# Layer C's first h loaded at the attention's end into shared SBUF, and half of the last projection of two tiles in FP32 inside layer C's last units

### What does this kernel compute?

```python
def c_mixer(x, rms_g, w_in, conv_w, conv_b, dt_bias, a_log, d_skip, g_y, w_out, S0, conv_state):
    h = rms_norm(x, rms_g)
    z, xbc, dt = _split(h @ w_in, SPLIT_C)
    xbc, new_conv = causal_conv(xbc, conv_state, conv_w, conv_b)
    xs, Bm, Cm = _split(silu(xbc), (D_INNER_C, G_C * N_C, G_C * N_C))
    dt = softplus(dt + dt_bias)
    y, S = ssd_scan(xs, Bm, Cm, dt, -exp(a_log), S0)
    y = (y + d_skip * xs) * silu(z)
    y = rms_norm(y, g_y)            # in 4 groups of 512 channels
    return x + y @ w_out, S, new_conv
```

### What was edited?

**The first h.** One SBUF tensor `first_h`, allocated outside all phases, takes the place of h buffers and some others of the two attention phases, and is layer C's first h buffer. Window attention's SP list loads the h of tiles 0, 1 and 2 into it at its `end`, before the last tile's own stores and behind waits for the tensors that lay there, and for tile 15's stores. Layer C's SP list no longer has these loads, and in its PE list the three slots come before the state's transposes.

**Half a projection ahead.** Column half 0 of the last projection for tiles 1 and 0 is computed by PE in plain FP32 (16 matmuls each instead of 48) in units 15 and 16 and in `end`, with raw w_out and with y, loaded by SP in unit 14 and multiplied by `g_y` by POOL. w_out's second half is loaded in unit 15. The last projection takes the weight halves in the other order, and runs tiles 0 and 1 with half 1 only; the sums for half 0 wait in PSUM.

```diff
@@ program: shared SBUF @@
+        first_h = two_views(nc, ctx, "first_h_raw", "first_h", [P, 2 * KT * (DEC + 2 * P)])
...
@@ layer_swa, SP @@
             def end(x):
                 store_h1(Tile(x.t - 1))
                 store_dt(Tile(x.t - 1))
+                sp.wait_ge(s["qtr_full"], NT)
+                sp.wait_ge(s["sc_added"], 4 * NT)
+                sp.wait_ge(s["hT_out"], 32 * (NT - 1))
+                for t, col, R in ((0, 0, DEC), (1, DEC, P), (2, DEC + P, P)):
+                    for dst, src in zip(c["first_h"], (d["h1h"], d["h1l"])):
+                        sp.dma_start(dst[:, :, col:col + R].bitcast(F32), src[t]...[:, :, 0:R]).then_inc(c["h_in0"], 16)
                 store_x1(x)
...
@@ layer_c, SP @@
             def start(first):
                 first_state(0)
-                load_pair(1, 0, True)
                 load_ac(first, None)
...
+                if g + 1 == GC and isinstance(t, int) and t == NT - 3:
+                    sp.wait_ge(s["z_full"], NT * g + NT - 2)
+                    sp.wait_ge(s["uj_full"], 3 * (16 * GC - 2))
+                    sp.wait_ge(s["y_out"], 16 * (NT * g + 2))
+                    for i, R, y, _ in ahead:
+                        sp.dma_start(y[:, :, :], d["yT"][i][:, :, 0:R]).then_inc(s["ahead_in"], 16)
+                if g + 1 == GC and isinstance(t, int) and t == NT - 2:
+                    sp.wait_ge(s["z_full"], NT * GC)
+                    sp.wait_ge(s["uj_full"], 48 * GC)
+                    sp.dma_start(wc1, a["w_out_c"][0]...[:, :, N:DM]).then_inc(c["wc1_in"], 16)
@@ layer_c, POOL @@
                         ins.then_inc(s["pool_chain"], 1)
+                        i, R, y, _ = ahead[odd]
+                        pool.wait_ge(s["ahead_in"], 32)
+                        nc.gpsimd.tensor_tensor(y, y, bc(c["vec"][:, V_GY:V_GY + K], R), ALU.mult).then_inc(s["ahead_scaled"], 1)
@@ layer_c, PE @@
+            def output_ahead(n, lo, hi):
+                i, R, y, bank = ahead[n]
+                if lo == 0:
+                    pe.wait_ge(s["ahead_scaled"], n + 1)
+                    pe.wait_ge(c["wc_in"], 16)
+                    pe.wait_ge(s["uj_made"], 48 * GC)
+                for k in range(lo, hi):
+                    ins = M(bank[0:R, :], y[:, k, :], wc[:, k, :], start=(k == 0), stop=(k == K - 1))
+                if hi == K:
+                    ins.then_inc(s["ahead_full"], 1)
             def start(first):
-                first_state(0)
                 h = Half(0, 0, 0, True, 0)
                 channels(h, None, 0)
                 channels(h, None, 1)
+                first_state(0)
                 gate(first, None)
...
                     channels(two, nxt if cur.sample else cur, 0)
+                if nxt is not None and alone(cur):
+                    output_ahead(0, 0, 6)
...
+                if nxt is None:
+                    output_ahead(0, 6, K)
                 if alone(cur):
...
             def end(last):
+                output_ahead(1, 0, 8)
                 pe.wait_ge(s["srow_made"], 2 * GC)
                 turned(last)
+                output_ahead(1, 8, K)
+                pe.wait_ge(s["ahead_full"], 2)
@@ project_c @@
-        B_SUM = (psum[0:2], psum[2:4])
+        B_SUM = ((psum[1], psum[2]), (psum[0], psum[3]))
...
-                sp.dma_start(raw[1], a["w_out_c"][0]...[:, :, N:DM]).then_inc(s["wc1_in"], 16)
...
@@ project_c, DVE (ACT alike, with y_high) @@
-            def start(x, n):
-                for n in range(2):
+            def start(x, after):
+                for n in (1, 0):
                     for k in range(K):
-                        if n == 0 and k == 3:
+                        if n == 1 and k == 2:
                             low(x)
+                        if n == 0 and k == 0:
+                            low(after)
...
             def step(x, n, m):
-                low(n)
+                if not x.sample:
+                    low(n)
                 sums(x)
@@ project_c, PE @@
             def both(x):
                 pe.wait_ge(s["y_low"], x.t + 1)
+                if x.fixed and x.t < 2:
+                    columns(x, 1).then_inc(s["sum_full"], 2)
+                    if x.t == 1:
+                        pe.wait_ge(s["w_low"], 2 * K)
+                    return
                 for n in range(2):
-                    columns(x, n)
+                    columns(x, n).then_inc(s["sum_full"], 1)
```

More of the change, by code:

```diff
@@ L167, in program @@
         d["yT"] = nc.dram_tensor("yT", [NT, P, DI // P, P], F32).ap()
-        for n in "wc_in wx_in wz_in0 wz_in1 x_high x_low".split():
+        for n in "wc_in wc1_in wx_in wz_in0 wz_in1 x_high x_low".split():
             c[n] = nc.alloc_semaphore(f"c_{n}")
@@ L334, in layer_gla @@
         xn = spare[:, n_a:n_a + DM]
-        hh = [sb(f"hT_high{i}", [P, KT, P], F32R) for i in range(2)]
-        hl = [sb(f"hT_low{i}", [P, KT, P], F32R) for i in range(2)]
+        h4 = [w["first_h"][1][:, i * DM:(i + 1) * DM].rearrange("p (k r) -> p k r", k=KT) for i in range(4)]
+        hh, hl = h4[0:2], h4[2:4]
         qk = spare[:, n_a + DM:n_a + DM + 512]
@@ L346, in layer_gla @@
         ekd = sb("ekd", [P, 2, P])
-        qz = sb("qz", [P, HA, P])
+        qz = w["first_h"][0][:, 4 * DM:4 * DM + HA * P].rearrange("p (h r) -> p h r", h=HA)
         kd = sb("kd", [P, 2, P])
@@ L878, in sb @@
             return ctx.enter_context(nc.sbuf_tensor(name, shape, dtype))
-        bias = sb("bias", [P, HB, 2 * P])
+        shared, shared_r = w["first_h"]
+        bias = shared[:, 2 * DM:4 * DM].rearrange("p (h k) -> p h k", h=HB)
         wdt = sb("wdt", [P, KT, HC])
@@ L885, in layer_swa @@
         raw = w["raw_b"]
-        hh, hl = sb("h0T_high", [P, KT, P], F32R), sb("h0T_low", [P, KT, P], F32R)
+        hh, hl = [shared_r[:, i * DM:(i + 1) * DM].rearrange("p (k r) -> p k r", k=KT) for i in range(2)]
         oh, ol = sb("oT_high", [P, KT, P], F32R), sb("oT_low", [P, KT, P], F32R)
@@ L894, in layer_swa @@
         zb = [sb(f"zb{i}", [P, HB * HD]) for i in range(2)]
-        qn = sb("qn", [P, HB * HD])
+        qn = shared[:, 4 * DM:4 * DM + HB * HD]
         qT = sb("qT", [P, HB // 2, P])
@@ L1697, in layer_c @@
         xr = wc[:, :, :].rearrange("p k n -> p (k n)")[:, 0:KT * CG].rearrange("p (k n) -> p k n", k=KT)
-        hh = [sb(f"h_high{i}", [P, KT, (DEC if i == 0 else 0) + 2 * P], F32R) for i in range(2)]
-        hl = [sb(f"h_low{i}", [P, KT, (DEC if i == 0 else 0) + 2 * P], F32R) for i in range(2)]
+        hh, hl = [[c["first_h"][i], sb(f"h_{n}1", [P, KT, 2 * P], F32R)] for i, n in enumerate(("high", "low"))]
         acb = sb("acb", [P, HPG, P])
@@ L1720, in layer_c @@
         st = sb("st_c", [P, 8])
-        s = names(nc, "c", """zw_high zw_low h_in0 h_in1 ac_in s0_in
+        s = names(nc, "c", """zw_high zw_low h_in1 ac_in s0_in
             act_norm dve_conv dve_y dve_w dve_norm pool_chain pool_step tail_set
@@ L1732, in layer_c @@
         slot_ct = lambda g, i: (16 + g, 20 + g, 4 * g, 4 * g + 1, 4 * g + 2, 4 * g + 3)[i]
+        K, N = DI // P, DM // 2
+        h_raw = c["first_h_raw"]
+        flat = lambda raw, R: raw[:, 0:K * R].rearrange("p (k r) -> p k r", k=K)
+        ahead = ((1, P, flat(h_raw[1], P), psum[0]), (0, DEC, flat(h_raw[0], DEC), psum[1]))
+        wc1 = region[0][:, K * N:2 * K * N].rearrange("p (k n) -> p k n", k=K)
         class Half:
@@ L2456, in sums, with start @@
                     V.tensor_tensor(y, y, B_SUM[x.buf][n][0:x.R, :], ALU.add).then_inc(s["sum_made"], 1)
-            def start(x, n):
-                for n in range(2):
+            def start(x, after):
+                for n in (1, 0):
                     for k in range(K):
-                        if n == 0 and k == 3:
+                        if n == 1 and k == 2:
                             low(x)
-                        dve.wait_ge(s["w_high"], K * n + k + 1)
+                        if n == 0 and k == 0:
+                            low(after)
+                        dve.wait_ge(s["w_high"], K * (1 - n) + k + 1)
                         V.scalar_tensor_tensor(low_half[n][:, k, :], raw[n][:, k, :], c["vec"][:, V_GY + k:V_GY + k + 1],
```

29 lines of the change are left out of this document (17 added, 12 removed).

### What does the profiler show before the change?

The page is one execution under the profiler, slowest core; times in us unless marked ns, Lnnn a source line. Parts: engine busy times, 40 slices in busy tenths (PEclk is TensorE's granted clock), DMA queues, the critical chain, the costliest instruction groups (busy, mean ns, idle before and its releaser), DMA issues. The chain is left out here.

```text
span 2828.7 us, 47696 instructions
## 1 busy us (share of the span) xinstructions
PE 2644.5 (93%) x17692; PEld 2168.2 (77%) x17692; DVE 1617.0 (57%) x3380; ACT 1468.9 (52%) x3263; POOL 45.4 (2%) x165
## 2 busy tenths in 40 slices
PE   5999999599999994999989999899989999599999
PEld 3788888367777773888878888788877888288887
DVE  4343444545656654577777777777787777621111
ACT  4465555544455543466666667566675666510000
POOL 0000000100000000000000000000000000000000
PEclk9999999799999996999999999999999999799999
DMA  4322221433333336333435334433335332322221
GB/s 176 112 79 81 93 89 64 147 99 110 124 118 124 124 105 196 110 103 96 109 92 155 105 105 131 120 106 104 96 102 163 96 95 60 125 96 106 89 89 61
DMA packets 272067, 308.04 MB, mean 109 GB/s; under 512 B 49943, under 2 KB 206106, under 8 KB 269754
## 3 DMA queue, kind: packets, MB, share of 16 engines
q1 hardware_dynamic: 269938, 300.73, 33.7%
q10 hardware_dynamic: 1992, 5.48, 0.5%
HBM read 221.85 MB, written 84.30 MB: 108 GB/s over the span
## 5 line engine op out<-in xcount | busy, mean ns | idle before, releaser
L2256 PE MATMUL bank<-h_high,region 128*128 128x256 f32 (+1 forms) x3072 | 592.9, 294 | 10.8 <-DMA h_low<-h1T_low_d 8.3
L2256 PEld LDWEIGHTS bank<-h_high,region 128*128 128x128 f32 x3072 | 491.0, 192 | 49.7 <-issue 29.9
L2256 PE MATMUL bank<-h_low,region 128*128 128x256 f32 (+1 forms) x1536 | 437.9, 285 | 0.0
L2256 PEld LDWEIGHTS bank<-h_low,region 128*128 128x128 f32 x1536 | 293.4, 191 | 0.0
L2088 DVE SCALAR_TENSOR_TENSOR conv_acc<-u,convw,conv_acc 128x256 f32<-128x256 f32 (+1 forms) x576 | 247.3, 485 | 27.2 <-ACT conv_acc L1964 24.9
L2247 PE MATMUL bank<-wz_high,h_high 128*128 128x512 f32 (+1 forms) x544 | 239.6, 440 | 4.8 <-DVE region L2176 4.8
L2483 PE MATMUL bank<-region,yT_high 128*128 128x512 f32 (+1 forms) x544 | 212.6, 391 | 5.5 <-DVE yT_low L2448 5.5
L2247 PE MATMUL bank<-wz_high,h_low 128*128 128x512 f32 (+1 forms) x544 | 215.3, 396 | 0.0
L2247 PE MATMUL bank<-region,h_high 128*128 128x512 f32 (+1 forms) x544 | 214.9, 395 | 0.0
L2456 DVE TENSOR_TENSOR x_in<-x_in,bank 128x512 f32<-128x512 f32 (+1 forms) x34 | 23.3, 687 | 274.0 <-PE bank L2483 274.0
L1497 PE MATMUL bank<-region,h0T_high 128*128 128x512 f32 (+1 forms) x544 | 175.0, 403 | 3.7 <-DMA h0T_low<-h0T_low_d 3.7
(11 more groups left out here) (317 smaller groups left out, 6077.7 us busy)
## 6 DMA issues: line engine op xcount, KB each, us to landing
h_high<-h1T_high_d SPq DMA_DIRECT2D x64, 512.0 KB, 6.1
h_low<-h1T_low_d SPq DMA_DIRECT2D x64, 512.0 KB, 6.8
acb<-acT SPq DMA_DIRECT2D x64, 512.0 KB, 4.3
yT<-yT_t SPq DMA_DIRECT2D x64, 256.0 KB, 3.7
yT_in<-yT SPq DMA_DIRECT2D x16, 1024.0 KB, 5.4
xin<-in_x_prompt SPq DMA_DIRECT2D x16, 512.0 KB, 3.7
h0T_high_d<-hT_high SPq DMA_DIRECT2D x16, 512.0 KB, 2.6
h0T_low_d<-hT_low SPq DMA_DIRECT2D x16, 512.0 KB, 3.5
```

The source lines that it names most:

```text
L2256: ins = M(out, wt[:, k, col:col + P], y[h.par][:, k, h.h0:h.h0 + h.n], start=(k == 0 and p == 0), stop=(k == KT - 1 and p == 2))
```

### How long did it take before?

| | |
|---|---|
| time, 3 runs | 2830.3 us median (2826.71 to 2834.64) |
| profiled execution | 2830.61 us, its span 2828.7 |
| mean granted TensorE clock | 0.970 of full speed |
| busy, share of the span | PE 93%, DVE 57%, ACT 52%, POOL 2% |
| layer C | from 1110.39 |
| last projection, first matmul | 2449.97 |

### What was expected?

The kernel was taken to end on TensorE's last 1536 back-to-back matmuls behind a 14.68 us load, with PE's idle gaps before them. 2830.61 − 11.35 − 17.5 = 2801.8, so 2802 us, range 2796 to 2811.

### Faster or slower?

New time over old: 0.9909, so faster.

The changed kernel takes 2805.64 us (median of 4 runs, 2802.91 to 2809.58) against 2831.51 beside it: a ratio of 0.9909, interval 0.9891 to 0.9926, so 0.9% faster, clear of the 0.3% that a measurement can tell. Run again later beside other kernels it gave 0.9912 (0.9899 to 0.9926). The forecast was 2802, range 2796 to 2811.

A forecast was written before the change was run, and what follows sets the result against it.

The forecast's parts named there:

- A: Layer C's start: h loaded early, slots before the state's transposes; gives 11.35 us, bounds 13.1 (DVE not pacing the gate) and 10.2.
- B: Half a projection in FP32 inside the last units: gives 17.5 us, its 4.3 cost ahead of the barrier included.
- The taps are held by POOL's product: Unit 15: POOL's 5.08 us product holds DVE's conv taps until 2403.6, 3.85 late.
- POOL's second product: Last units: POOL's smaller product (1.27) between two taps, among other troubles of 1 to 5 us each; 4 in 100 beyond.
- FP32 at full clock: Units 15, 16 and `end`: each FP32 128x512 matmul taken at 0.86 us, bounds 0.85 and 1.71.
- The rival of 1.71: All 32 FP32 matmuls run at the 1.2 GHz level, 54.7 us instead of 27.5: 2832.2; 5 in 100.
- The clock behind the first six: Unit 15, transposes of x to the state's addition: full clock since PE has just worked, 6.9 us instead of 9.25.
- Layer C's end: Passage from unit 15's gate to the output block's start: 47.8 us instead of 43.5, block starts 4.3 later.
- The output block: Last projection: DVE paces it, tile 2 starts 30.8 us after the block's start instead of 52.6.
- The first rival: Unit 15: POOL and DVE run side by side, taps not held, 1.7 us gained: 2800.3; 14 in 100.
- The second rival: Layer C's start: early load of h gives nothing, the slots still wait: 2813.1; 7 in 100.
- the third: Last units: slower because FP32 matmuls run at the 1.2 GHz level, output block 34.75 late: 2832.2; 5 in 100.

The follow-up runs named there:

- A alone: The changed kernel without the half projection ahead, only the early load of the first h and the slots' new order: 2817.38 against 2828.59 us before, ratio 0.9967.
- the low weights first: The changed kernel with DVE's gate low weights of layer C ahead of the state's copy: gate ends 18.3 us after the layer's start instead of 19.5.
- the changed kernel again: The changed kernel, unedited, run again beside other kernels on the same chip: 2805.47 us, ratio 0.9912 to the kernel before.
- B alone: The changed kernel with the first h loaded in layer C's start again, half projection ahead kept: 2812.74 against 2828.59 us before, ratio 0.9946.
- the product in pieces: The changed kernel with POOL's product as 16 pieces per tile: output block starts 53.7 us after unit 15's gate, 4.6 later.
- the early load alone: The kernel before plus early first h and w_out's second half loaded in unit 15, no FP32 matmuls ahead: 2817.41 us.

### Why was the prediction right?

- **A.** Right in each step: the loads' slack, the 11.95 of the slots (11.67 from 1109.62 to 1121.29), the order that leaves DVE ahead of the gate. 11.15 against 11.35. A alone shows that it is worth that much and B doesn't need it. One bound was wrong: 13.1 without DVE's pace leaves out the transposes, which the prediction itself puts at 0.45; with the low weights first, the gate ended 12.3 earlier than before.
- **The taps are held by POOL's product.** Right, and shown three ways: with it 4.48, without it 1.27, with a POOL memset in its place 1.27. The size was off: 3.61 for the product, where the 5.08 of the earlier trace rows was taken. That product began at 527.54, inside a two-input DVE operation that lasted until 528.12, so some 0.6 of the 5.08 is POOL's own waiting, an estimate; in the changed kernel the same product took 5.21 and began 0.72 ahead of such an end, and both leave 4.49. The rest may come from its two full tensors; here one factor is 16 columns, each repeated 128 times, but that wasn't tried. It also began 1.1 later than forecast, 1.8 ahead of the gate's end. The two errors nearly cancel, which is luck: it ended 1.8 after the gate, forecast 2.2, and the transposes of x came 8.3 after the gate, forecast 9.0.
- **POOL's second product**, priced at 1 to 5 us as a rival, held DVE's last step of the convolution for 0.3.
- **FP32 at full clock.** 0.88 to 0.94 against 0.86 in this execution, with 1.00 granted in three of the four places and 0.93 in the group of ten. The rival of 1.71 is refuted. But the first six matmuls aren't always at the upper level: they took some 1.2 each in three other traces (the changed kernel again, B alone, the product in pieces).
- **The clock behind the first six**, taken as full without proof, was right: 6.91 against the forecast 6.9, and 9.2 to 9.3 in the three traces without ahead work (before, A alone, the early load alone). In the other traces with ahead work it lies between 6.9 and 8.3, at 1.00 to 0.79.
- **Layer C's end, +5.4 against +4.3.** Unit 15 went better than forecast (the state's addition 0.7 late instead of 1.5). Unit 16 was taken too small: the C·state group ran at 0.50 and the ten matmuls at 0.93, so the transposes of y came 12.9 after unit 16's transposes of x, where the forecast's own times make 11.2 (2417.3 and 0.75 more as before, to 2429.3; 11.2 is also what it took in the two traces with 1.00 granted there, the changed kernel again and B alone). When `end` begins its first eight matmuls, 0.4 is left of this. The other 0.7 lies in `end`: a group of eight took 7.0 instead of 6.88, the transposes 0.6 instead of 0.45, and the barrier 1.5 instead of 1.2.
- **The output block.** 30.5 against 30.8, on DVE's list as written. The prediction credited the early load with nothing of its own beyond its cover; alone it gave 2.4.
- **The first rival** (POOL and DVE side by side) was priced at 1.7. Its mechanism is refuted by the three taps.
- **The second rival** (the early load gives nothing) is refuted by A alone, the third by the FP32 prices.

### What carries over to other kernels?

Work moved into an engine's idle time is paid by whom it blocks, not by where it runs: 32 FP32 matmuls, 29 us of PE's time, cost 1.3 to 2.7 us, in part because they kept the granted clock up in a stretch that ran at half level before, and the helper's one POOL instruction cost 2.7 to 4.1 by holding DVE. Put such a helper on the engine that would be held, at a point where that engine waits anyway. And after a move, read again which engine sets each stage's end: matmuls that were on the path at the end of one block were nearly hidden at the start of the next.

### What did the runs show of the hardware?

- A POOL product over 128x2048 stopped a two-input DVE operation for nearly its whole remaining length (3.2 of 3.4 us), a POOL memset of the same tile (1.81 us) not at all.
- It goes both ways: POOL's product took 3.89 and 3.77 where it began 0.43 and 0.31 ahead of a tap's end, which leaves 3.47 in both.
- Cut in 16, the product took 7.90 instead of 3.61 beside the same taps; DVE lost 0.96 over nine taps. From start to start a piece of 128x128 took 0.36 with no tap beside it and 0.54 between taps. 16 times 0.36 is 5.7, so about half of the added 4.3 is the price of cutting, and half is waiting for DVE.
- Where PE had stood idle for 5.0 us, the next 9.3 us of unit 15 had 0.52 granted; with six FP32 matmuls in that place it was 1.00 in the changed kernel's trace, 0.79 where 2.6 us of idle time stood ahead of the six.
